# A two-layer decoder step in split fp32: preparing the output projection's rows piece by piece, and its first two units interleaved

**Trace summary.** One profiled execution on the slowest core, in us unless ns is written; L12 is line 12 of the kernel. 1 busy time (PEld: TensorE's weight loads), 2 busy tenths in 40 slices (PEclk: granted clock), 3 DMA queues, 4 the chain that ended last, 5 costly groups with the idle time before them and its releaser, 6 DMA issues.

```text
span 1856.8 us, 41960 instructions
## 1 busy us (share of the span) xinstructions
PE 1748.8 (94%) x14517; PEld 1630.2 (88%) x14517; DVE 859.5 (46%) x1132; ACT 692.5 (37%) x1299; POOL 1149.2 (62%) x990
## 2 busy tenths in 40 slices
PE   5999999999999998999899799999999999998798
PEld 2999999999999988999799688889798888887798
DVE  4424214322422117354568856565657666575500
ACT  3333333333333434444444243323333333333333
POOL 1566666666666765777377556566665656663575
PEclk9999999999999999999899899999999999999899
DMA  8577888788783455656464577767667776764453
GB/s 247 169 254 254 263 262 267 250 255 263 256 257 121 149 154 195 207 177 220 144 196 129 172 228 210 238 196 248 207 203 238 217 241 201 241 219 130 166 160 106
DMA packets 274470, 385.92 MB, mean 208 GB/s; under 512 B 18711, under 2 KB 210604, under 8 KB 273836
## 3 DMA queue, kind: packets, MB, share of 16 engines
q1 hardware_dynamic: 269226, 375.53, 64.2%
q10 hardware_dynamic: 5156, 9.39, 1.4%
HBM read 375.46 MB, written 25.90 MB: 216 GB/s over the span
## 4 chain that ended last, share of the span: by engine, by line
PE 37%; POOL 27%; issue 27%; DVE 8%; POOLq 1%; ACT 1%; DMA 0%; DVEq 0%; ACTq 0%; SPq 0%
PE ps L664 32%; POOL w_lo L599 27%; PE ps L668 4%; DVE big L1312 2%; DVE big L1310 1%; POOLq L598 1%; DVE big L1400 1%; DVE big L1248 0%; DVE big L1402 0%; DVE big L1376 0%; DVE big L1406 0%; DVE big L1371 0%; DVE big L1345 0%; DVE big L1340 0%; DVE big L1407 0%
## 5 line engine op out<-in xcount | busy, mean ns | idle before, releaser
L599 POOL TENSOR_TENSOR w_lo<-wring,w_hi 128x512 fp32r<-128x512 f32 x672 | 913.2, 1364 | 451.2 <-ACT w_hi L1535 375.6
L664 PE MATMUL ps<-hn_hi,w_hi 128*128 128x320 f32 x2960 | 950.3, 321 | 51.7 <-DVE hn_lo L1141 30.0
L664 PE MATMUL ps<-hn_hi,w_lo 128*128 128x320 f32 x2960 | 922.6, 312 | 0.0
L664 PE MATMUL ps<-hn_lo,w_hi 128*128 128x320 f32 x2960 | 922.2, 312 | 0.0
L664 PEld LDWEIGHTS ps<-hn_hi,w_hi 128*128 128x128 f32 x2960 | 562.9, 190 | 84.0 <-issue 55.8
L664 PEld LDWEIGHTS ps<-hn_lo,w_hi 128*128 128x128 f32 x2960 | 563.3, 190 | 1.6 <-issue 0.2
L664 PEld LDWEIGHTS ps<-hn_hi,w_lo 128*128 128x128 f32 x2960 | 561.8, 190 | 0.5
L1535 ACT CAST w_hi<-wring 128x512 fp32r<-128x512 f32 x480 | 297.1, 623 | 549.1 <-PE ps L664 537.4
L605 POOL TENSOR_SCALAR w_hi<-wring 128x512 fp32r<-128x512 f32 x128 | 84.5, 660 | 150.1 <-PE ps L664 88.3
L664 PE MATMUL ps<-big 128*32 128x512 f32 (+7 forms) x1216 | 138.7, 378 | 14.8 <-POOL big L627 10.0
L317 ACT COPY big<-ps 128x512 f32<-128x512 f32 x160 | 86.9, 589 | 175.7 <-PE ps L668 174.4
(11 more groups left out here) (155 smaller groups left out, 1270.8 us busy)
## 6 DMA issues: line engine op xcount, KB each, us to landing
wring<-in_w_in_a SPq DMA_DIRECT2D x128, 512.0 KB, 5.4
big<-in_cache_kv SPq DMA_DIRECT2D x128, 512.0 KB, 5.6
wring<-in_cache_kv SPq DMA_DIRECT2D x192, 256.0 KB, 3.8
wring<-in_w_qz SPq DMA_DIRECT2D x128, 256.0 KB, 4.2
wring<-in_w_kv SPq DMA_DIRECT2D x48, 512.0 KB, 3.6
wring<-in_w_out_a SPq DMA_DIRECT2D x32, 512.0 KB, 3.4
wring<-in_w_qz SPq DMA_DIRECT2D x32, 512.0 KB, 4.0
wring<-in_state_win SPq DMA_DIRECT2D x64, 256.0 KB, 3.9
```

Source lines behind the costliest of these rows:

```text
L599: nc.gpsimd.tensor_tensor(w_lo[:, h], raw, as_f32(w_hi[:, h]), ALU.subtract).then_inc(split_out, 1)
L664: return nc.tensor.matmul(out, lhsT, rhs, start=start, stop=stop, **kw)
```

**Starting point.**

| what | value |
|---|---|
| time, median of 3 (range) | 1854.41 us (1849.55 to 1857.34) |
| the profiled execution's own time, and its span | 1858.66 us, 1856.8 us |
| TensorE matmul busy | 1748.8 us, 94% of the span |
| VectorE, ScalarE, GpSimd busy | 46%, 37%, 62% |
| mean granted TensorE clock | 0.977 |
| convolution steps end, output projection begins | about 570 us, about 1714 us |
| spacing of the last units of the output projection | 14.7 us |

**Computes.**

```python
# 256 prompt rows and 8 x 8 sample rows, D = 2048
def short_conv_layer(x, prev, g, w_in, w_conv, w_out):      # layer 0
    b_gate, c_gate, h, z = split(rms_norm(x, g) @ w_in, 4)
    conv = ...                                              # 3 taps over c_gate * h
    y = silu(z) * (b_gate * conv)
    return x + y @ w_out
def nsa_out(x, o3, zg, w_out):                              # end of layer 1
    o = (o3 * zg).sum(axis=branches)                        # 3 branches x 16 heads x 128
    return x + o @ w_out
```

**Change tried.** Last convolution step: it is taken out of the loop on ScalarE and VectorE, and the pieces of `MIXED` are split inside it. Output projection: TensorE's transposes no longer wait for the last gate product; the window branch's end is split, and its denominator, `win_end` and the last two heads' sums come after the other fourteen heads; prompt and sample columns of a piece are split on their own; TensorE takes the first halves of units 0 and 1, then their second halves. The residual `x1` comes back in two transfers, one of them earlier.

```diff
+        OUT_ORDER = [(0, 0), (1, 0), (0, 1), (1, 1)] + [(u, half) for u in range(2, 8) for half in range(2)]
...
                 if first and n == 2:
-                    sp.wait_ge(ots_out, 4)
-                    sp.dma_start(xT, x1_dram.rearrange("p (k t) -> p k t", k=KT)).then_inc(x1_back, 16)
+                    sp.wait_ge(m_free, B * NMU + 1)
+                    sp.wait_ge(s_free, B * NSU + 1)
+                    sp.dma_start(xT[:, 4:KT], x1[:, 4:KT]).then_inc(x1_back, 16)
+                if first and n == 3:
+                    sp.wait_ge(ots_out, 3)
+                    sp.dma_start(xT[:, 0:4], x1[:, 0:4]).then_inc(x1_back, 16)
+                u, half = OUT_ORDER[i * 8 + n]
...
-            pe.wait_ge(zg_out, B * 3 + 1)
...
-            pe.wait_ge(ots_out, 1)
-            for u in range(8):
-                if u >= 2:
+            for n, (u, half) in enumerate(OUT_ORDER):
+                if half == 0 and u >= 2:
                     pe.wait_ge(x2_out, u - 1)
...
+                if n == 3:
+                    pe.wait_ge(ots_out, 3)
+                half_unit(G_OUT + n * HALF, 2 * (u % 2), half, GATED if u == 0 else 0,
+                          (lambda: turn(u - 1)) if n == 4 or half == 0 and u > 2 else (lambda: turn(0)) if n == 3 else None)
...
+            def conv_step(i, last):                       # VectorE
...
+                if last:
+                    for q in range(HALF):
+                        rest(q, MIXED, mixed)
                 done(3)
...
+                if last:
+                    for q in range(HALF, PIECES):
+                        rest(q, MIXED, mixed)
...
-            win_begin(B - 1)
+            win_bank(B - 1)
...
+            def gates(n, heads):
+
+                link(gate(1, heads))
+                gate(2, heads).then_inc(ots_out, 1)
+                dve.wait_ge(ots_out, n)
...
+            def rest_sample(q):
+
+                dve.wait_ge(hn_hid, PIECES * (GATED - 1) + q + 1)
+                d, x = gated_sample(q)
+                v.tensor_tensor(hn_lo[d], x, as_f32(hn_hi[d]), ALU.subtract).then_inc(hn_out, 1)
+
+            groups = slice(0, 4), slice(4, 14), slice(14, 16)
+            for heads in groups[:2]:
+                gate(0, heads)
+            rest_prompt(0)
+            rest_prompt(1)
+            dve.wait_ge(os_full, 1)
+            gates(1, groups[0])
+            rest_sample(0)
+            rest_sample(1)
+            gates(2, groups[1])
+            for q in range(2, 7):
+                rest_prompt(q)
+                rest_sample(q)
+            gate_denominator(B - 1, 2)
             win_end(B - 1)
...
+            gate(0, groups[2])
+            gates(3, groups[2])
+            rest_prompt(7)
+            rest_sample(7)
+            dve.wait_ge(x1_back, 32)
...
+                if last:                                  # ScalarE, in its conv_step
+                    for q in range(PIECES):
+                        lead_w(i, 0, 28 + q, 29 + q)
+                        act.wait_ge(w_used, HS + U_MIX * HALF - PIECES + q + 1)
+                        act.wait_ge(y_out, q + 2)
+                        lead_piece(q, mixed)
...
-            lead(GATED, gated, lambda q: (ots_out, q // 2 + 1), lambda q: lead_out(q, q + 1) if q < HS else None)
-            done = HS
+            for q in range(HS):
+                lead_prompt(q)
+                lead_out(q, q + 1)
+            act.wait_ge(ots_out, 1)
+            lead_sample(0)
+            lead_sample(1)
+            act.wait_ge(ots_out, 2)
+            for q in range(2, 7):
+                if q >= HS:
+                    lead_prompt(q)
+                lead_sample(q)
+            lead_out(HS, 12)
+            act.wait_ge(ots_out, 3)
+            lead_prompt(7)
+            lead_sample(7)
+            done = 12
```

More of the change, by code:

```diff
@@ L285, in build @@
         x1_back = sem("x1_back")
+        gp_hid = sem("gp_hid")
         ots_out, x2_out, y_full, y_free = sem("ots_out"), sem("x2_out"), sem("y_full"), sem("y_free")
@@ L338, in mixed, with gated_prompt, gated_sample @@
             return [((slice(None), piece(q)), yT[:, piece(q)])]
-        def gated(q):
-            return [((slice(None), piece(q), slice(0, NP)), qP[:, piece(q)]),
-                    ((slice(None), piece(q), slice(NP, NT)), oTs[:, piece(q)])]
+        def gated_prompt(q):
+            return (slice(None), piece(q), slice(0, NP)), qP[:, piece(q)]
+        def gated_sample(q):
+            return (slice(None), piece(q), slice(NP, NT)), oTs[:, piece(q)]
+        OUT_ORDER = [(0, 0), (1, 0), (0, 1), (1, 1)] + [(u, half) for u in range(2, 8) for half in range(2)]
         SMAX, SSUM = 52, 56
@@ L551, in out_load @@
             def out_load(i, n, first):
+                x1 = x1_dram.rearrange("p (k t) -> p k t", k=KT)
                 if first and n == 2:
-                    sp.wait_ge(ots_out, 4)
-                    sp.dma_start(xT, x1_dram.rearrange("p (k t) -> p k t", k=KT)).then_inc(x1_back, 16)
+                    sp.wait_ge(m_free, B * NMU + 1)
[5 more added lines that the diff above has]
+                u, half = OUT_ORDER[i * 8 + n]
                 for q in range(2):
-                    s, row, col = (2 * n + q) % WS, (2 * (n % 2) + q) * D // 4, i * 4 * UNIT + n // 2 * UNIT
+                    s, row, col = (2 * n + q) % WS, (2 * half + q) * D // 4, u * UNIT
                     if first and n == 0 and q == 0:
@@ L1183, in _ @@
             v.tensor_copy(tri[:], trif).then_inc(consts_used, 1)
-            with dve.Fori(0, B) as i:
-                link.enter(i, 6)
+            def conv_step(i, last):
                 done = lambda u: dve.wait_ge(w_used, (i * 8 + (1 + 2 * u + 2)) * HALF)
@@ L1226, in _ @@
                 v.tensor_tensor(yT[:, bass.ds(i * 2, 2), :], bc, ez, ALU.mult).then_inc(y_out, 1)
+                if last:
+                    for q in range(HALF, PIECES):
+                        rest(q, MIXED, mixed)
                 dve.wait_ge(kct_full, i + 1)
                 v.tensor_copy(kcT[:, bass.ds(i, 1)].rearrange("p o n -> p (o n)"), ps[:, 5, 0:P]).then_inc(kct_out, 1)
-            link.leave(B)
-            for q in range(PIECES):
-                rest(q, MIXED, mixed)
+            with dve.Fori(0, B - 1) as i:
+                link.enter(i, 6)
+                conv_step(i, False)
+            link.leave(B - 1)
+            conv_step(B - 1, True)
             with dve.Fori(0, 2) as i:
@@ L1318, in gate_products, with win_bank @@
                 v.tensor_tensor(zs, zs, ezm[:, :, NP:NT], ALU.mult).then_inc(zg_out, 1)
-            def win_begin(i):
+            def win_bank(i):
                 dve.wait_ge(ze_out, i * 3 + 2 + 2)
@@ L1324, in win_begin @@
                 v.tensor_tensor(zgP[:, 2], zgP[:, 2], ps[:, 6, :].rearrange("p (t q) -> p t q", t=2), ALU.mult).then_inc(s_free, 1)
-                gate_denominator(i, 2)
             def win_end(i):
@@ L1388, in main_step @@
                 if later:
-                    win_begin(i - 1)
+                    win_bank(i - 1)
+                    gate_denominator(i - 1, 2)
                 s_wait(0)
@@ L1483, in _ @@
             link.leave(B - 1)
-            win_begin(B - 1)
-            win_end(B - 1)
[L1488 to L1511, removed]
+            win_bank(B - 1)
+            def gate(br, heads):
+                cols, n = slice(heads.start * T, heads.stop * T), heads.stop - heads.start
+                for hb in range(2):
+                    bs = slice(4 * hb, 4 * hb + 4)
+                    o = oS[:, 0, bs, cols] if br == 0 else ps[:, 4 + 2 * (br - 1) + hb, :].rearrange("p (b c) -> p b c", b=4)[:, :, cols]
+                    z, dst = (a.rearrange("p h (b s) -> p b h s", s=T)[:, bs] for a in (zS[:, br, heads], (oadd if br else oTs)[:, heads]))
+                    ins = v.tensor_tensor(dst, o.rearrange("p b (h s) -> p b h s", s=T), z, ALU.mult)
+                link(ins)
+                if br:
+                    return v.tensor_tensor(oTs[:, heads], oTs[:, heads], oadd[:, heads], ALU.add)
@@ new lines, in gates, with rest_prompt @@
+            def gates(n, heads):
+                link(gate(1, heads))
+                gate(2, heads).then_inc(ots_out, 1)
+                dve.wait_ge(ots_out, n)
+            def rest_prompt(q):
+                dve.wait_ge(gp_hid, q + 1)
+                d, x = gated_prompt(q)
+                v.tensor_tensor(hn_lo[d], x, as_f32(hn_hi[d]), ALU.subtract)
+            def rest_sample(q):
+                dve.wait_ge(hn_hid, PIECES * (GATED - 1) + q + 1)
+                d, x = gated_sample(q)
+                v.tensor_tensor(hn_lo[d], x, as_f32(hn_hi[d]), ALU.subtract).then_inc(hn_out, 1)
@@ L1512, in _ @@
+            gate(0, groups[2])
[3 more added lines that the diff above has]
+            dve.wait_ge(x1_back, 32)
             for u in range(8):
-                dve.wait_ge(w_used, HS + G_OUT + 2 * HALF * (u + 1))
+                dve.wait_ge(w_used, HS + G_OUT + HALF * (3 if u == 0 else 2 * u + 2))
```

(32 more changed lines are left out.)

**Estimate beforehand.** TensorE was taken to bound the kernel, idle at both places touched. 6.5 us at the convolution's end and some 11 us in the output projection make 17.5 us less: 1837 us, between 1829 and 1846.

**Outcome.** New time over old: 0.9923, so faster.

The changed kernel takes 1840.25 us (median of seven, 1836.87 to 1846.96) against 1855.09 us: a ratio of 0.9923, 95% interval 0.9901 to 0.9945, or about 14 us less. The prediction was 17.5 us less.

The account below looks back on a forecast made before the run.

Parts of the forecast that it names:

- The idle TensorE at the convolution's end: After the last convolution step: TensorE's 3.65 us wait for the first low piece and 2.9 us of half clock go, 6.5 us.
- The late pieces: Convolution's end: pieces 4 to 7 come some 3 us late, but TensorE reaches piece 4 only about 7 us later.
- The earlier start of the output projection: Output projection: transposes need only the window product, about 1707.3; first granule near 1713.5 where projection began at 1726.4.
- the output projection's gain: Output projection: units 0 and 1 are done near 1751 instead of 1762.6, some 11 us.
- 29 us for four half units: Output projection: TensorE's time for the four half units of units 0 and 1, 29 us.
- 3 us of lower clock: Output projection, units 0 and 1: 3 us added to the four half units for half clock.
- 1 us for late pieces: Output projection, units 0 and 1: 1 us added for pieces 2 and 3.
- 4 to 6 us of waiting at the fourth half unit: Output projection: weights queue behind the third group's sums (about 1735) and a transfer, about 4 to 6 us.
- the ways to a slower kernel: Strongest: GpSimd's overlapping weight splits stretch VectorE's 35 us chain by half; 1860 us if unrolling gave nothing; slower: 0.03.

**Why the prediction was right in direction and 3 us too high.**

**The idle TensorE at the convolution's end was put at 6.5 us, and that was right.** The forecast was 3.65 us of waiting and 2.9 us of lower clock. The stretch from the last convolution product to the first residual addition went from 20.84 to 14.31 us, and TensorE has no wait left in it. With this part alone the kernel took 1849.11 us, a ratio of 0.9973 (0.9958 to 0.9989) to the kernel before. The late pieces come in time: a half unit of other pieces stands ahead of them, as forecast.

**The earlier start of the output projection was right in its mechanism.** TensorE's wait ahead of the transposes went from 7.52 to 0.90 us and the one behind them from 8.77 to 6.45; it starts 9.2 us after the last window product instead of 19.8. With this part alone the kernel took 1849.51 us, a ratio of 0.9966 (0.9953 to 0.9979).

**The term that was mis-sized is the output projection's gain, forecast as 11 us and measured as 7.0** (56.04 us to 49.04 from the last window product to the second residual addition). The forecast was a start 7 us after the window product, 29 us for four half units, 3 us of lower clock, 1 us for late pieces, and 4 to 6 us of waiting at the fourth half unit (the second half of unit 1). Its end was put near 1751, 44.4 us after the window product at 1706.6; its fourth half unit then begins a quarter of the 29 us before that:

| us after the last window product | forecast | measured |
|---|---|---|
| first granule | 7 | 9.2 |
| fourth half unit begins | 37.2 | 38.5 |
| second residual addition | 44.4 | 49.0 |

- The start was 2 us late, mostly because VectorE's subtractions of the first prompt pieces ran beside GpSimd's weight splits and took 3.43 us for two that take 0.69 each elsewhere. Among the ways to a slower kernel this slowing was named; in the sum it was left out. But the start does not set the end: with GpSimd's later splits held back it came 7.9 us after the window product, and the second residual addition still at 49.08. The lead was gone by the second half unit, which began at 18.7 us in both kernels.
- The wait at the fourth half unit was forecast, with its reason: the weights stand in the DMA queue behind the sums of the last two heads. It was taken as a length added to whatever start there is, but it is a date. The sums come 30.6 us after the window product (1732.46 - 1701.89; the forecast had 28.4), 30.5 us with the splits held back and 30.1 us with the output projection's part alone. In these three kernels the fourth half unit begins at 38.5, 38.5 and 38.4 us, though they started at 9.2, 7.9 and 8.7.
- The larger miss is behind that wait: from there to the second residual addition the changed kernel takes 10.55 us where the forecast had a half unit of 7.25, which makes 3.3 of the 4.6 us missed. The sum held no lower clock behind this wait; TensorE runs at 0.50 for 4 us and at 0.85 for 6.9 us, which costs 2.0 + 1.0 = 3.0 us on top of the 4.15 us of waiting.

**The main cause of the measured 14 us** is TensorE's idle time and low clock taken away at these two places, 6.5 and 7.0 us by their stretches, each found again when its part acted alone. **What it did not gain lies in a wait of the DMA queue, which the kernel before has too and the change moved by a half unit:** with only the late transfer of the residual moved behind the fourth half unit's weights, the wait of 4.15 us and the low clock after it went, the stretch fell from 49.04 to 42.04 us, and the kernel took 1834.24 us, a ratio of 0.9879 (0.9851 to 0.9906) to the kernel before.

What stays open: the several steps within the output projection's part were not tried one by one, and the late transfer was not tried together with held splits, nor in the kernel before.

**What to carry to other kernels.**

Splitting an operand by piece and starting with the halves that are ready saves the wait and also the slow clock behind it, if a half unit of ready work covers each late piece. When a wait stands in a DMA queue, read what is behind it: a transfer needed late, put ahead of loads needed early, cost 7 us here for one line. When a wait of TensorE goes into a sum, add what the lower clock behind it costs. And tell a delay that moves with the start from a date that something else sets; only the later of the two counts.

**What the runs showed of the hardware.**

VectorE is slowed beside GpSimd by the kind of its operands. Beside GpSimd's weight splits, VectorE's operations with two operands in SBUF stretch (an addition of 128x256: 0.97 us against 0.43; two subtractions of 128x128: 2.33 against 0.49), while those that read one operand from PSUM do not (two of 128x128: 0.48 us beside a split and 0.48 without one). GpSimd's splits took 1.51 us each in the changed kernel (6.04 for four); with the later ones held back until the first group's sums were written, these took 1.28 each (3.84 for three) and VectorE's two subtractions of 128x128 beside them bore the delay. The Trainium skill, "SBUF — State Buffer", section "SBUF: two separate sides", says that VectorE with two SBUF inputs and a GpSimd operation that reads SBUF take a shared pair of ports as an exclusive lock for a whole instruction; the rows above agree, and so does the way the slowness moved with the splits.

TensorE's granted clock fell towards its lower level (1.2 of 2.4 GHz) behind both longer waits of the changed kernel: 0.56 over the 5 us behind a wait of 6.45 us, and 0.50 over the 4 us behind one of 4.15 us. With that second wait taken out, 7.0 us came back and not 4.15. The Trainium skill, "TensorE: Matmul & The Clock Gate", section "What's actually happening", calls the throttled state the default that activity releases; these rows agree.
